# Splitting the token streams behind the last down tile of a two-layer diffusion backbone

### What does this kernel compute?

```python
for l in range(DEPTH):
    need_ctx = l < DEPTH - 1
    mod_lat = (silu_c @ ada_w[l] + ada_b[l])[:, None, :]
    mod_ctx = silu_cc @ ada_w[l] + ada_b[l]
    ...
    h_lat = modulate(rms_norm(x, norm_g[l, 0]), sh1, sc1)
    h_ctx = modulate(rms_norm(x_ctx, norm_g[l, 0]), csh1, csc1)
    ...  # y_lat, y_ctx: attention (l = 0) or gated delta rule (l = 1)
    x = x + gt1 * rms_norm(y_lat, norm_g[l, 1])
    h = modulate(rms_norm(x, norm_g[l, 2]), sh2, sc2)
    x = x + gt2 * rms_norm(swiglu(h, ffn_w_gate_up[l], ffn_w_down[l]), norm_g[l, 3])
    if need_ctx:
        x_ctx = x_ctx + cgt1 * rms_norm(y_ctx, norm_g[l, 1])
        hc = modulate(rms_norm(x_ctx, norm_g[l, 2]), csh2, csc2)
        x_ctx = x_ctx + cgt2 * rms_norm(swiglu(hc, ffn_w_gate_up[l], ffn_w_down[l]), norm_g[l, 3])
```

### What does the change do?

Behind the last down tile the streams go apart as they already do behind the attention's output. The last tile is multiplied once for the context and once for the latent columns (`last_down`), with its three weight parts awaited one by one. The context stream is normalized while the latent half is multiplied; `delta_held` then runs the context half of "ab", key 0 and key 1 before the latent half of the three. The first modulation group stays right behind the tile; the other two now come behind the context sum of squares. The square buffers grow from four to seven, two key chunks get high-part slots of their own, the gate logarithms move one step up, and the rotations of the last two query tiles move into the attention loop. The helpers of the attention's side (`post_part`, `x_part`, `h_part`, ...) take the number of the sub-layer as an argument.

```diff
-        pre_rstd, pre_sq, _ = norm_views("pre", BIG + 73728)
+        pre_rstd, pre_sq = at("pre_rstd", [T], F32, BIG + 73728), at("pre_sq", [SQUARES, T], F32, BIG + 75776)
...
-        RINGS = {"work": (2, 3, 4, 5, 6), "side": (7, 1), "att": (2, 3, 4, 5, 6, 1), ...
+        RINGS = {"work": (2, 3, 4, 5, 6), "side": (7, 1), "att": (3, 4, 5, 6, 2, 1), ...
...
+        SPARE.update({split_no["gdn", "k", n]: N_SPLIT - 1 + n for n in range(2, 4)})
... TensorE
-                if n == 0:
-                    project_together(2, 0, [("gdn",) + GDN_STEPS[m] for m in range(2)], (chunk_shape(key)[1], P), "gdn")
-                elif n >= WHOLE_AT:
+                if n >= WHOLE_AT:
                     project_whole(key)
-                elif n > 1:
+                elif n >= DELTA_HELD:
                     project(key, key, 0, "gdn")
...
+            def held_step(j, dsts, ws, s, k):
+                pe.wait_ge(h_parts[s], norm_no(j, k, s))
+                for key in dsts:
+                    width = dsts[key].shape[0]
+                    for a, b in ((0, 0), (0, 1), (1, 0)):
+                        m = nc.tensor.matmul(dsts[key][:, token_cols(s)], ws[key](a, k)[:, 0:width],
+                                             (h_hi, h_lo)[b][:, k, token_cols(s)],
+                                             start=(k == a == b == 0), stop=(k == KT - 1 and a == 1))
+                    if s and k == KT - 1:
+                        finish(m, key)
...
+            def delta_held():
+                held = [("gdn",) + GDN_STEPS[n] for n in range(DELTA_HELD)]
+                dsts = {key: take(key, "gdn")[0:chunk_shape(key)[1]] for key in held}
+                ws = {key: weights(key) for key in held}
+                for k in range(KT):
+                    held_step(2, dsts, ws, 0, k)
+                    if k >= 2:
+                        pre_step(2, 1, k - 2)
+                for k in range(KT - 2, KT):
+                    pre_step(2, 1, k)
+                for k in range(KT):
+                    held_step(2, dsts, ws, 1, k)
+
+            def last_down():
+                m = KT - 1
+                keys = [("down", 0, m, part) for part in range(len(DOWN_PARTS))]
+                ws = []
+                for s in range(2):
+                    job = y_job(1, m, s)
+                    dst = take(job)[:, token_cols(s)]
+                    for part, (a, b) in enumerate(DOWN_PARTS):
+                        if s == 0:
+                            ws.append(weights(keys[part]))
+                        last = three(dst, lambda p, k: ws[part](p, k - a),
+                                     lambda p, k: (act_hi, act_lo)[p][:, k, token_cols(s)],
+                                     range(a, b), part == 0, part == len(DOWN_PARTS) - 1)
+                        finish(last, keys[part] if s else ("downc", m, part))
+                        if s and part == 0:
+                            post_part(1, 0)
+                    done_at[job] = jobs[0]
+                ada(ada_after("gap1", 0))
+                post_part(1, 1)
+                pre_part(2, 0)
+                ada(ada_after("gap1", 1))
+                ada(ada_after("gap1", 2))
...
             ffn(0)
-            ada(ada_after("gap1", 0))
-            post_norm(1)
             if LAST_SUB == 3:
-                ada(ada_after("gap1", 1))
-                pre_norm(2)
-                ada(ada_after("gap1", 2))
+                delta_held()
...
             for n in range(len(ATT_UNITS) + TURN_LAG + 2):
+                if n in HEADS_LATE:
+                    head_turns(HEADS_LATE[n], "out")
                 if n < len(ATT_UNITS):
                     scores(n)
... ScalarE
+            def down_held():
+                take_part(1, KT - 1, 0)
+                post_part(1, 0)
+                for k in range(KT):
+                    square_part(2, k, 0)
+                    if k == 3:
+                        take_part(1, KT - 1, 1)
+                    if k == 5:
+                        post_part(1, 1)
+                first = split_no["gdn", "ab", 0]
+                split_to(first + 1)
+                pre_part(2, 0)
+
+                def squares(k):
+                    if k < KT:
+                        square_part(2, k, 1)
+                    if k == 0:
+                        split_to(first + 2)
+                h_part(2, 0, squares)
+                pre_part(2, 1)
+
+                def steps(k):
+                    if k in (4, 7):
+                        split_to(first + DELTA_HELD + k // 7)
+                h_part(2, 1, steps)
... VectorE
+            def down_held():
+                sum_part(1, KT - 1, 0)
+                def last_sum(k):
+                    if k == 4:
+                        sum_part(1, KT - 1, 1)
+                x_part(1, 0, last_sum)
+                wait_evacuated(dve, post_job(1, 1))
+                for k in range(2):
+                    renorm(1, k, 1)
+                    if k:
+                        add_x(1, k - 1, 1)
+                first = split_no["gdn", "ab", 0]
+                split_to(first + 1)
+                def updates(k):
+                    if k < 6:
+                        renorm(1, k + 2, 1)
+                    if k < 7:
+                        add_x(1, k + 1, 1)
+                    if k == 1:
+                        split_to(first + 2)
+                h_part(2, 0, updates)
+                def steps(k):
+                    if k in (6, 9):
+                        split_to(first + DELTA_HELD + k // 9)
+                h_part(2, 1, steps)
...
             for n in range(len(ATT_UNITS) + TURN_LAG + 2):
+                if n in HEADS_LATE:
+                    head_steps(HEADS_LATE[n])
                 if n < len(ATT_UNITS):
                     maxima(n)
...
+HEADS_LATE = {1: len(QKV_STEPS), 2: len(QKV_STEPS) + 1}
 HELD = 5
+DELTA_HELD = 3
+SQUARES = 7
```

More of the change, by code:

```diff
@@ L503, in backbone, with norm_no, acc_no, y_job @@
         h_parts.append(h_ready)
[L505 to L516, removed]
+        def norm_no(j, k, s):
+            return (j if s else j - 1) * KT + k + 1
+        def acc_no(i, m, s):
+            return i * KT + m + 1 if s or i == 0 else KT + 1
+        def y_job(i, m, s):
+            return ("y" if s else "yc", i, m)
+        def post_job(i, s):
+            return ("post" if s else "postc", i)
+        def pre_job(j, s):
+            return ("pre" if s else "prec", j)
         def token_cols(s):
@@ L922, in gdn_scalar @@
                         keys_out(act, job)
+                if n == 1:
+                    job = ("ab_turned", 0)
+                    act.wait_ge(gate_pre, 1)
+                    b = bank(job)[:, 0:16 * GH].rearrange("p (c n) -> p c n", c=CHUNKS)[:, :, 2 * GH:4 * GH]
+                    release(nc.scalar.activation(beta_g, b, ACT.Exp, scale=-1.0), job)
+                    link(nc.scalar.activation(gates[:, 2], gates[:, 2], ACT.Exp))
+                    nc.scalar.activation(alog_row, alog_row, ACT.Exp)
+                    nc.scalar.activation(gates[:, 2], gates[:, 2], ACT.Ln, bias=one).then_inc(gate_exp, 1)
                 if n < LAST:
@@ L1138, in inverse_back, with gate_inputs @@
                 last.then_inc(diagonal_ready, 2)
+            def gate_inputs():
+                job = ("ab_turned", 0)
+                wait_product(dve, job)
+                row = lambda ap: ap.unsqueeze(1).to_broadcast([P, CHUNKS, 2 * GH])
+                link(nc.vector.tensor_tensor(gates[:, 0], bank(job)[:, 0:16 * GH].rearrange(
+                    "p (c n) -> p c n", c=CHUNKS)[:, :, 0:2 * GH], row(dt_row), ALU.add))
+                nc.vector.tensor_scalar(gates[:, 1], gates[:, 0], 0.0, None, ALU.max)
+                link(nc.vector.tensor_scalar(gates[:, 2], gates[:, 0], -1.0, None, ALU.mult))
+                nc.vector.tensor_tensor(gates[:, 2], gates[:, 2], gates[:, 0], ALU.min).then_inc(gate_pre, 1)
             for n in range(LAST + 1):
+                if n == 1:
+                    gate_inputs()
                 if n < WHOLE_AT:
@@ L1150, in gdn_vector @@
                                                 h_lo[:, k, CTX:T].bitcast(F32), ALU.add).then_inc(h_whole_ready, 1)
[L1151 to L1162, removed]
+                if n == 2:
                     dve.wait_ge(gate_exp, 1)
@@ L1565, in pre_norm @@
                     pe.wait_ge(pre_sq_ready, i * KT + k + 1)
-                    m = nc.tensor.matmul(dst[:, lo:T], ones, pre_sq[:, k % 4, lo:T],
+                    m = nc.tensor.matmul(dst[:, lo:T], ones, pre_sq[:, k % SQUARES, lo:T],
                                          start=(k == 0), stop=(k == KT - 1))
@@ L1584, in attention_out @@
                     for m in range(KT):
-                        w = weights(("attout", m))
-                        finish(three(take(y_job(m, s))[:, token_cols(s)], w, lambda part, k: (h_hi, h_lo)[part][:, k, token_cols(s)],
```

(117 more changed lines are left out.)

175 lines of the change are left out of this document (77 added, 98 removed).

### Where does the old version spend its time?

The page is one execution under the profiler, slowest core; times in us unless marked ns, Lnnn a source line. Parts: engine busy times, 40 slices in busy tenths (PEclk is TensorE's granted clock), DMA queues, the critical chain, the costliest instruction groups (busy, mean ns, idle before and its releaser), DMA issues.

```text
span 1227.5 us, 18416 instructions
## 1 busy us (share of the span) xinstructions
PE 1173.6 (96%) x7329; PEld 934.3 (76%) x7329; DVE 619.8 (50%) x1013; ACT 568.2 (46%) x1089; POOL 121.2 (10%) x117
## 2 busy tenths in 40 slices
PE   6899989999999999999999889999989998999997
PEld 3577745469997777778888648788879976888886
DVE  2532258764742322332222276489986535666653
ACT  2622246774652223232222274856355535766642
POOL 0030320110010111011000000010015100111100
PEclk9899999999999999999999989999979998999999
DMA  9754656651334434334333452234203041766661
GB/s 342 225 163 143 186 171 239 210 138 33 106 101 123 137 121 130 118 108 116 95 95 98 147 140 77 69 78 114 68 20 87 2 120 53 211 184 188 187 189 69
DMA packets 222896, 159.56 MB, mean 130 GB/s; under 512 B 14795, under 2 KB 191325, under 8 KB 222813
## 3 DMA queue, kind: packets, MB, share of 16 engines
q1 hardware_dynamic: 222032, 158.11, 43.2%
q10 hardware_dynamic: 780, 0.29, 0.1%
HBM read 157.33 MB, written 1.05 MB: 129 GB/s over the span
## 4 chain that ended last, share of the span: by engine, by line
PE 81%; DVE 8%; ACT 6%; issue 2%; DMA 1%; SPq 1%; POOL 0%; DVEq 0%; ACTq 0%; POOLq 0%
PE bank L1458 42%; PE bank L1469 6%; PE bank L1690 5%; PE bank L1470 3%; PE bank L1445 2%; PE bank L1619 2%; PE bank L1762 2%; PE bank L1516 1%; PE bank L1547 1%; PE bank L1772 1%; DVE blocks L1095 1%; PE bank L1566 1%; DVE outer L1093 1%; PE bank L853 1%; DMA w_raw<-in_ada_w 1%
## 5 line engine op out<-in xcount | busy, mean ns | idle before, releaser
L1458 PE MATMUL bank<-h_both,w_hi 128*128 128x512 f32 (+1 forms) x1184 | 358.2, 385 | 0.1
L2181 DVE TENSOR_TENSOR w_lo<-w_raw,w_hi 128x1024 fp32r<-128x1024 f32 (+1 forms) x152 | 190.4, 1253 | 222.5 <-ACT w_hi L1849 221.5
L1458 PE MATMUL bank<-h_both,w_lo 128*128 128x512 f32 (+1 forms) x688 | 254.5, 370 | 0.0
L1458 PEld LDWEIGHTS bank<-h_both,w_hi 128*128 128x128 f32 x1184 | 217.6, 188 | 48.1 <-issue 6.1
L1849 ACT ACTIVATE w_hi<-w_raw 128x1024 fp32r<-128x1024 f32 (+1 forms) x152 | 157.8, 1038 | 76.4 <-PE bank L1458 52.8
L1458 PEld LDWEIGHTS bank<-h_both,w_lo 128*128 128x128 f32 x688 | 129.7, 188 | 22.4
L1470 PE MATMUL bank<-h_both,w_lo 128*128 128x256 f32 x308 | 86.5, 281 | 0.0
L1469 PE MATMUL bank<-h_both,w_hi 128*128 128x512 f32 x231 | 83.0, 398 | 1.4 <-DVE h_both L2238 1.0
L1458 PE MATMUL bank<-act_hi,w_hi 128*128 128x512 f32 x176 | 68.5, 389 | 0.0
L1458 PE MATMUL bank<-act_lo,w_hi 128*128 128x512 f32 x176 | 68.5, 389 | 0.0
L1458 PE MATMUL bank<-act_hi,w_lo 128*128 128x512 f32 x176 | 68.5, 389 | 0.0
(11 more groups left out here) (326 smaller groups left out, 2004.4 us busy)
## 6 DMA issues: line engine op xcount, KB each, us to landing
w_raw<-in_ada_w SPq DMA_DIRECT2D x96, 512.0 KB, 5.3
w_raw<-in_ffn_w_gate_up SPq DMA_DIRECT2D x88, 512.0 KB, 3.8
w_raw<-in_ffn_w_down SPq DMA_DIRECT2D x38, 512.0 KB, 3.9
w_raw<-in_gdn_w_in SPq DMA_DIRECT2D x32, 512.0 KB, 4.0
w_raw<-in_attn_w_in SPq DMA_DIRECT2D x14, 512.0 KB, 4.0
w_raw<-in_gdn_w_out SPq DMA_DIRECT2D x8, 512.0 KB, 5.4
w_raw<-in_ffn_w_down SPq DMA_DIRECT2D x8, 384.0 KB, 3.3
w_raw<-in_attn_w_in SPq DMA_DIRECT2D x8, 256.0 KB, 3.6
```

The source lines that it names most:

```text
L1458: m = nc.tensor.matmul(dst, stationary(a, k), moving(b, k), start=(first and k == kk[0] and a == b == 0), stop=(last and k == kk[-1] and a ...
L2181: nc.vector.tensor_tensor(w_lo[where[key] % N_RAW][:, 0:tiles, 0:w], raw_slot(key)[:, 0:tiles, 0:w], w_hi[hi_slot(m)][:, 0:tiles, 0:w].bit ...
```

### What were the times without the change?

| | |
|---|---|
| time, median of 3 runs (lowest to highest) | 1230.65 us (1228.9 to 1231.52) |
| the profiled execution's own time | 1229.24 us |
| its span | 1227.5 us |
| mean granted TensorE clock | 0.983 of full speed |
| TensorE (PE) busy | 1173.6 us, 96% |
| VectorE (DVE) busy | 619.8 us, 50% |
| ScalarE (ACT) busy | 568.2 us, 46% |
| GpSimd (POOL) busy | 121.2 us, 10% |
| window 698 to 730 us (behind the last down tile): PE busy, clock | 24.77 of 32.00 us, 0.89 |
| window 155 to 185 us (start of attention): PE busy, clock | 25.28 of 30.00 us, 0.94 |

### Faster or slower?

Change in run time: +0.74%.

The changed kernel takes 1239.16 us (1237.94 to 1239.68, four runs) against 1229.97 us before: the ratio is 1.0074, with a 95% interval from 1.0058 to 1.009. It is slower by about 9.2 us; 1227.0 us was forecast.

The account below looks back on a forecast made before the run. TensorE, busy 96% of the span, was taken to bound the kernel. 1230.65 - 1 (gap behind the last down tile) - 2.7 (start of attention) = 1227.0 us, 8 times in 10 between 1220.0 and 1232.0.

Parts of the forecast that it names:

- the gap behind the last down tile: TensorE's idle time from the last down tile to the third key projection: splitting the tile by tokens gives back about 1 us.
- the start of attention: VectorE's waits of 1.80 and 2.04 us for GpSimd's cosine products: two units of maxima run there, gaining about 2.7 us.
- the sum of the gap: Behind the last down tile, all steps together put the third key projection at about 739 us against 739.80.
- the landing: First delta weights, behind the delayed modulation products, take 4.0 us to land; ScalarE stands until about 709 us.
- the latent products: Latent half of the delta projections on TensorE, expected from 726 to 735 us.
- The stage from the first context h to the latent sum: Behind the last down tile: context h from 714 us, latent sum at about 723 us.
- The first context h: Behind the last down tile: ScalarE stands until about 709 us, context h comes from 714 us.
- The wait of nearly 4 us: Third key projection waits nearly 4 us for a bank that ScalarE frees only behind the gate inputs, until about 739 us.
- The strongest way to the other side: Delta weights land some 5 us later than counted, behind delayed modulation products, eating both gains: about 1233 us; slower overall 0.15.
- Square buffers: Seven square buffers, like the other small moves, were put at 0.

### Why was the prediction wrong?

The forecast was 1227.0 us: 1 us gained in the gap behind the last down tile and 2.7 us at the start of attention. The time rose to 1239.16 us. The direction failed in the gap; the gain at attention was there, and larger. With the query rotations moved and the down tile left undivided ("the rotations alone") the kernel took 1224.46 us, so the split and the small moves that go with it cost 14.7 us.

**The main cause.** The first delta weights land too late for the early normalization. ScalarE has to round them before it forms the context's rstd, and it stood for 4.54 + 3.06 = 7.6 us waiting for them to land, while the sum it needed was ready. TensorE in turn stood for 11.15 us ahead of the first delta product, where it had stood for 3.00, and that product came no earlier than in the undivided kernel: 36.6 us behind the last tile's start against 36.5. When the modulation products and their loads were moved up between the down tiles, so that the weights had landed in time, ScalarE's wait was gone, and the first delta product and the third key projection came 7.8 and 7.5 us earlier, counted from the last tile's start. That is about half of the 14.7 us. Against the undivided kernel with the same early products, the third key projection then came 1.8 us later instead of 10.4.

**The step that failed is the sum of the gap.** The prediction had this wait in it, so the wait alone is not its miss. It set the third key projection 56.3 us behind the last tile's start (739 against 682.71 us; 57.1 in the kernel before), and it came 67.5 us behind it. The 11.2 us are the sum of the terms below: 2.6 for the landing, 2.7 from there to the first context product, 4.9 up to the latent sum, 0.4 from there to the first latent product, 1.2 in the latent products, less 0.6 behind them.

**The landing: named, and too early by 2.6 us.** The prediction saw the order: the second modulation group moves behind the context sum, the weights' loads with it, and ScalarE waits for them. Counted from the last tile's start, it let ScalarE stand until 26.3 us (709 against 682.71 in the kernel before); ScalarE stood until 28.9 (707.40 against 678.52). It had taken 4.0 us to land, the median over the 32 loads of these weights; the load that mattered took 5.52. The small chunk for "ab" was ahead of it in the queue (148 GB/s from 702.4 to 704.0 us, 1,040 of the 1,245 packets under 512 bytes) and other delta chunks behind it; what of this made it longer was not separated. With the second modulation group put back ahead of the sum, the load's turn came 4.3 us earlier, but it took 7.30 us behind the modulation chunks: the landing came 2.5 us earlier and the time went to 1238.09 us, no measurable change.

**The stage from the first context h to the latent sum was mis-sized most.** The prediction took 9 us (714 to 723) and did not say what sets the pace. Measured: 715.08 to 729.0 us, 13.9 us. TensorE sets it: a step has nine products of 0.12 us and one sum of 0.43 us, 1.5 us in all, and the first steps ran at the lower clock. The squares of the latent tokens were done at 721.1 us, but the sums stand between the context products in TensorE's order and ended 7.9 us later. A product put in to fill a wait also delays what stands behind it. This is read from the trace; no run took the sums out of that order.

**The first context h was mis-sized too.** From the landing to the first context product the prediction gave 5 us (709 to 714); it took 7.7 (707.40 to 715.08). VectorE needed 5.2 us of it (709.7 to 714.9), since the latent updates and key 1's low part stand ahead of the first low part. Taking the updates out of the first steps alone gained about 1 us of the first product, and the time stayed at 1238.41 us. The latent products took 10.2 us instead of 9.

**The clock and the pauses were left out.** TensorE's three waits in the gap (11.15, 3.43 and 1.96 us) were each followed by 3.5 to 3.9 us at 1.2 GHz, at most 5.3 us in all by their granted clock. The Trainium skill, page "TensorE: Matmul & The Clock Gate", section "HAM oscillation — how this bites in real kernels", describes a kernel whose products start at the lower level again after each wait for a load; here the waits were for VectorE and ScalarE, and the products behind them ran at 0.50, 0.52 and 0.54. The price is an upper bound, as the kernel before shows: it has two such stretches here (0.57 for 4.0 us, 0.54 for 3.7 us, 3.4 us by the same price), the rotations alone have none, and in both the third key projection comes 57.1 us behind the last tile's start. In the changed kernel that projection itself, which has nothing else to wait for, took 7.3 us instead of 5.6. And between 885 and 941 us the changed kernel has a second pause that the profile puts down to nothing it shows, 4.4 us in two against 2.3 in one; it is 2.3 us longer there.

**What held.** The wait of nearly 4 us between the end of the held products and the third key projection came, with 3.4 us (742.6 to 746.0): the bank is freed behind the gate inputs. The strongest way to the other side let the weights land some 5 us later than counted and gave 1233 us. They landed 2.6 later; it had the right engine waiting for the right load, but most of the miss lay in terms that it left as they were.

**Attention.** Two units of maxima do run in VectorE's waits: 1.80 and 2.04 us fell to 0.71 and 0.35, 2.8 us in all, and the forecast was 2.7. With the rotations alone, TensorE's last attention products start at 268.92 instead of 273.19 us, 4.3 us earlier. The other 1.5 us were not foreseen; the window from 155 to 185 us, granted 0.94 of the clock before, was granted 1.00, worth 1.8 us at most, and what it was worth was not tried. The time is 5.5 us less. The rest does not come from the gap, where the lead stays at 4.3 us up to the third key projection (735.51 against 739.80), but for the most part arises behind 1,010 us: there the next sum of squares took 5.50 instead of 6.27 us, at a granted clock of 0.93 (1,010 to 1,035 us) against 0.86 (1,015 to 1,040).

**Square buffers.** Seven instead of four gained nothing behind attention, as forecast: the lead is 4.2 us when the attention's output begins (270.09 against 274.28 us) and still 4.2 us at the latent gate products (339.81 against 344.00). In the gap they were not tried apart from the split.

### What carries over to other kernels?

When work is reordered to start a chain earlier, follow the loads of that chain as well: which product frees the slot they land in, where that product stands in the new order, and what is already in the queue ahead of them. A wait for such a load costs most when it stands in an in-order engine ahead of something that did not need it, as the rounding of the weights stands here ahead of the rstd. Look for slow products behind each new wait of TensorE, but charge them only where TensorE sets the pace, and add up TensorE's own steps wherever fillers and the next stage's sums share its order.

### What did the runs show of the hardware?

- The clock does not follow the length of a wait alone. With the rotations alone TensorE had waits of 2.28 and 3.00 us in the gap and kept 1.00 (rows below); the kernel before had waits of 2.29 and 3.00 us there and ran at 0.57 from 705.2 to 709.2 us and at 0.54 from 719.1 to 722.8.

```profile
700.94 9.12 PE L1566 MATMUL bank<-pre_sq,tab 128*128 128x512 f32 x16 [2.28 <-ACT pre_sq L1880]
709.99 1.91 PE L1445 MATMUL bank<-w_raw,silu_pad 128*12 128x512 f32 x16
714.89 0.62 PE L1516 MATMUL bank<-h_both,w_hi 128*32 128x512 f32 x2 [3.00 <-DVE h_both L2253]
```

- The undivided gap of the rotations alone was granted 1.00. With its modulation products moved up ahead of the last tile it was granted 0.70 from 702 to 720 us, and its first delta products 0.50; its waits there were also longer (2.14, 4.12 and 4.83 us).
- All five kernels measured with the split show two unexplained pauses of TensorE where the inverses of the delta rule are joined (4.2 to 4.5 us in all), the three without it one (2.0 to 2.5 us). What makes them was not tried. The lower clock is not it: from 894 to 935 us the kernel before was granted 0.83 and has one pause, the changed kernel was granted 0.84 from 902 to 945 and has two.
- Of the 14.7 us that the split costs, the part that is neither the late landing, nor the third key projection at the lower clock, nor the second pause was not taken apart further, and the smaller moves that came with the split were not varied alone. The shares overlap, since a shorter wait can also change the clock behind it.
